# Inner activation rows at a stride of 2304 bytes, each shifted by its own 0 to 224 bytes

**Profiler page.** How to read it: one execution, slowest core, us unless ns; L and a number is a source line. 1 busy time by engine, 2 the same in 40 slices (tenths; PEclk the granted TensorE clock), 3 DMA queues, 4 the chain that set the end, 5 groups by cost and what they waited for, 6 DMA issues and landing times.

```text
span 2057.3 us, 26250 instructions
## 1 busy us (share of the span) xinstructions
PE 2013.4 (98%) x10148; PEld 1574.5 (77%) x10148; DVE 1135.5 (55%) x2020; ACT 867.9 (42%) x1381; POOL 917.4 (45%) x1157
## 2 busy tenths in 40 slices
PE   6999999999999999999999999999999999999998
PEld 2877676888888767768888888786776788888877
DVE  5366758988393579955522231466996543222235
ACT  4542434443233556784322222445578532222242
POOL 1344205876566325541555555302355155555540
PEclk9999999999999999999999999999999999999999
DMA  9034631322323211103333323322111332332331
GB/s 328 25 108 143 217 123 50 105 94 80 121 84 102 89 42 42 62 21 123 92 103 103 99 86 103 102 69 83 42 42 42 103 97 98 103 103 83 102 102 62
DMA packets 188299, 194.26 MB, mean 94 GB/s; under 512 B 8592, under 2 KB 184080, under 8 KB 187792
## 3 DMA queue, kind: packets, MB, share of 16 engines
q1 hardware_dynamic: 187600, 189.44, 28.5%
q10 hardware_dynamic: 576, 3.15, 0.4%
HBM read 190.48 MB, written 2.10 MB: 94 GB/s over the span
## 4 chain that ended last, share of the span: by engine, by line
PE 88%; DVE 6%; POOL 2%; ACT 2%; DMA 1%; issue 1%; SPq 0%; DVEq 0%; ACTq 0%; POOLq 0%
PE ps L808 20%; PE ps L810 20%; PE ps L809 20%; PE ps L827 3%; PE ps L829 3%; PE ps L828 3%; PE ps L855 2%; POOL wl L2900 1%; DVE mix L2512 1%; PE ps L844 1%; PE ps L845 1%; PE ps L846 1%; PE ps L1355 1%; PE ps L1428 1%; PE ps L1411 1%; PE ps L1374 1%
## 5 line engine op out<-in xcount | busy, mean ns | idle before, releaser
L2900 POOL TENSOR_TENSOR wl<-ring,wh 128x256 fp32r<-128x256 f32 x1008 | 754.2, 783 | 807.5 <-ACT wh L1465 807.2
L1465 ACT ACTIVATE wh<-ring 128x1024 fp32r<-128x1024 f32 (+1 forms) x298 | 309.0, 1044 | 311.1 <-PE ps L810 256.9
L808 PE MATMUL ps<-xh,wh 128*128 128x512 f32 (+1 forms) x976 | 383.1, 393 | 2.6 <-POOL wl L2900 2.6
L810 PE MATMUL ps<-xh,wl 128*128 128x512 f32 (+1 forms) x976 | 380.6, 390 | 0.0
L809 PE MATMUL ps<-xl,wh 128*128 128x512 f32 (+1 forms) x976 | 380.6, 390 | 0.0
L808 PE MATMUL ps<-acts,wh 128*128 128x512 f32 x880 | 343.5, 390 | 0.7 <-POOL wl L2900 0.4
L810 PE MATMUL ps<-acts,wl 128*128 128x512 f32 x880 | 342.4, 389 | 0.0
L809 PE MATMUL ps<-acts,wh 128*128 128x512 f32 x880 | 342.4, 389 | 0.0
L2512 DVE SCALAR_TENSOR_TENSOR mix<-ps,par,mix 128x441 f32<-128x441 f32 (+2 forms) x352 | 213.7, 687 | 29.3 <-ACT mix L1712 29.3
L808 PEld LDWEIGHTS ps<-xh,wh 128*128 128x128 f32 (+1 forms) x976 | 183.0, 188 | 47.0 <-issue 9.1
L810 PEld LDWEIGHTS ps<-xh,wl 128*128 128x128 f32 (+1 forms) x976 | 183.0, 187 | 39.4
(11 more groups left out here) (443 smaller groups left out, 3031.4 us busy)
## 6 DMA issues: line engine op xcount, KB each, us to landing
ring<-in_w_ff_dram SPq DMA_DIRECT2D x64, 1024.0 KB, 5.2
ring<-in_w_in_dram SPq DMA_DIRECT2D x28, 1024.0 KB, 5.0
ring<-in_ffn_w_up_dram SPq DMA_DIRECT2D x22, 1024.0 KB, 4.9
ring<-in_w_ada_dram SPq DMA_DIRECT2D x17, 1024.0 KB, 5.0
ring<-in_w_out_dram SPq DMA_DIRECT2D x12, 1024.0 KB, 5.1
ring<-in_ffn_w_down_dram SPq DMA_DIRECT2D x8, 1024.0 KB, 5.0
ring<-in_w_ple_gate_dram SPq DMA_DIRECT2D x8, 1024.0 KB, 5.0
early<-in_w_ada_dram SPq DMA_DIRECT2D x7, 1024.0 KB, 10.8
```

Source lines behind the costliest of these rows:

```text
L808: t.matmul(b[0:m, 0:n], s.hi[:, k, a:a + m], x2[0][:, k, :], start=k == ks[0], stop=False)
L810: i = t.matmul(b[0:m, 0:n], s.lo[:, k, a:a + m], x2[0][:, k, :], start=False, stop=k == ks[-1])
L1465: a.activation(s.hi[:, :, c], s.ap[:, :, c], ACT.Copy).then_inc(*up("hi", "hi", name, hf))
L2900: i = p.tensor_tensor(s.lo[:, k:k + 2, c], s.ap[:, k:k + 2, c], s.hi[:, k:k + 2, c].bitcast(F32), ALU.subtract)
```

**Timings so far.**

| quantity | before |
|---|---|
| median of 3 runs | 2058.86 us (2058.7 to 2059.43) |
| span of the profiled execution, first to last instruction | 2057.3 us |
| TensorE busy, as the profile models it | 2013.4 us, 98% |
| VectorE, ScalarE, GpSimd busy | 1135.5, 867.9, 917.4 us |
| share of TensorE in the chain that ended last | 88% |
| mean granted TensorE clock | 0.997 of full speed |

**Computes.**

```python
# first block, sequence 512, width 1024, inner width 2816
a = dwconv2d_grid(h @ w_up, conv_w, conv_b)
val, gate = split(a, 2)
y = (gelu(gate) * val) @ w_down
...
# second block, two layers, inner width 4096
h = h + concatenate([att, hm]) @ w_out
u = rms_norm(h, g_mlp) @ w_ff1
h = h + square(relu(u)) @ w_ff2
gate = sigmoid(rms_norm(h, g_ple) @ w_ple_gate + b_ple_gate)
h = h + gate * (p_i @ w_ple)
```

**Patch.**

`Rows` replaces the even `[p, j, t]` view. Row `j` of a high or low set now begins at `576 * j + m` words instead of `512 * j`, where `m` comes from the table `MORE`. The table has one list for high rows and one for low rows of each set, in words of 4 bytes. The four sets of 4096 words become sets of 4608 words, and the tiles that lie behind them in memory move up. No instruction, wait or size of an operand is added, removed or changed.

```diff
+MORE = {('f', 0): ([0, 0, 0, 0, 0, 0, 0, 0], [0, 4, 8, 12, 16, 20, 24, 28]),
+        ('f', 1): ([0, 0, 0, 0, 0, 0, 0, 0], [0, 1, 2, 3, 5, 6, 7, 10]),
+        (0, 0): ([0, 4, 8, 12, 16, 20, 24, 28], [0, 4, 8, 12, 16, 20, 24, 28]),
+        (0, 1): ([0, 32, 8, 40, 16, 48, 24, 56], [0, 32, 8, 40, 16, 48, 24, 56]),
+        (1, 0): ([0, 16, 0, 16, 0, 16, 0, 16], [16, 0, 16, 0, 16, 0, 16, 0]),
+        (1, 1): ([0, 4, 8, 12, 16, 20, 24, 28], [16, 20, 24, 28, 32, 36, 40, 44])}
...
+class Rows:
+    def __init__(self, t, o, more):
+        self.rows = [t[:, o + 576 * j + m:o + 576 * j + m + 512] for j, m in enumerate(more)]
+
+    def __getitem__(self, at):
+        return self.rows[at[1]]
...
-            acts = sb("acts", 16384, F32R, where=low)
-            U1 = [[acts[:, (2 * u + v) * 4096:(2 * u + v + 1) * 4096].rearrange("p (j t) -> p j t", j=8)
-                   for v in range(2)] for u in range(2)]
+            acts = sb("acts", 4 * 4608, F32R, where=low)
+            U1 = [[Rows(acts, (2 * u + v) * 4608, MORE["f", u][v]) for v in range(2)] for u in range(2)]
...
-                a0 = sb(f"acts{l}0", 8192, F32R, where=low)
+                a0 = sb(f"acts{l}0", 9216, F32R, where=low)
...
-                    a1 = sb(f"acts{l}1", 8192, F32R, where=high)
+                    a1 = sb(f"acts{l}1", 9216, F32R, where=high)
...
-            n.U = [[a[:, v * 4096:(v + 1) * 4096].rearrange("p (j t) -> p j t", j=8) for v in range(2)] for a in (a0, a1)]
+            n.U = [[Rows(a, 4608 * v, MORE[l, u][v]) for v in range(2)] for u, a in enumerate((a0, a1))]
```

**Forecast.** The prediction took TensorE, with matmuls starting back to back, to bound the kernel. With the inner-row step staying at 226.7 ns the sum was 0 us, giving 2059 us, with a range of 2050 to 2067 us.

**Effect.** The kernel now needs 0.64% more time.

The changed kernel takes 2071.78 us (2070.24 to 2071.83, 4 runs) where the kernel before takes 2058.78 us: 1.0064 times as long, with a 95% interval of 1.005 to 1.0078. That is 13.0 us slower.

What follows compares the result with a forecast made beforehand.

Steps and rivals of the forecast that it cites:

- the step of 2832 matmuls: TensorE matmuls reading inner rows, (880 + 64) x 3 = 2832: the step was expected to stay at 226.7 ns, change 0 us.
- equal steps over `xh`, `acts` and weight rows: Nine matmuls over `xh` and `xl`, and nine over `acts`, take 2.04 us each, so nothing ties the step to place.
- the fixed part of 13.3 ns: In each TensorE matmul, about 13.3 ns beside 106.7 ns per 256 columns; claimed the same for `acts`, `xh` and weight rows.
- odd places: Rows before all begin on round addresses, so the equal steps do not show odd ones; no size given.
- a slower end: Some 1,200 inner-row reads off 64-byte multiples double their fixed part: 16 us, about 2075 us; slower by over 0.2%, chance 0.17.
- a faster end: Inner-row matmuls' fixed part, from rows meeting at one memory place, vanishes: 38 us, about 2021 us; faster by over 0.2%, chance 0.15.

**Why the prediction was wrong.**

**What was measured, and its cause.** The change made the kernel 13.0 us slower, 2071.78 us against 2058.78 us. TensorE's mean step from one 512-column matmul over inner rows (the tiles of `acts`) to the next grew from 226.8 to 231.6 ns, and on 2832 such steps that is 13.5 us. The cause is where a moving row (the activations that stream through TensorE) begins, modulo 256 bytes, against where the weight rows that TensorE reads begin, modulo 256 bytes. With 512 moving columns and weight tiles of 128 columns, the step is 226.7 ns where the two agree; with one and the same disagreement for a whole set it was 229 to 238 ns. Two runs show it together. With rows 2304 bytes apart and no shift, every row at a multiple of 256 bytes like the weights, a kernel took 2057.5 us, the time of before (ratio 1.0003, 0.9994 to 1.0013). With the weights moved by 64 bytes, inner rows moved by 64 or 320 bytes had 226.7 to 227.4 ns, while inner rows that were not moved, and the products over `xh` and `xl` that no edit had touched, rose from 226.7 to 233.3 ns.

**Right: what bounds the kernel and what could change.** The prediction said that TensorE's back-to-back matmuls set the time, that nothing but the place of rows changes, and that the place could act only through the step of 2832 matmuls. So it was: with rows 2304 bytes apart and no shift the time was that of before, the counts of instructions are the same, the writers of the inner rows kept their durations (VectorE 693 ns for a low row where it took 692), and TensorE's idle time stayed within half a microsecond of before (span less busy time: 44.3 us after, 43.9 us before).

**Wrong: the step that failed.** The prediction took equal steps over `xh`, `acts` and weight rows, at different addresses, as evidence that the step doesn't depend on addresses, and put the change of the step at 0. But the inner rows, `xh`, `xl` and the split weights all lay at multiples of 256 bytes in the kernel before, so those rows compared one place with itself. Nor did the fixed part of 13.3 ns, which the prediction called the same for both lengths of row, test anything: it is what a straight line through two lengths leaves, and any two steps have such a line. The prediction noted that odd places were not seen and gave that no weight in its sum. In place of 0, the step grew by 4.8 ns.

**What the trace of the kernel before held.** One product there did read rows at another place. The context rows (`ctxr`) begin 192 bytes past a multiple of 256, and its weight rows at multiples of 256. Its steps have 256 moving columns; in the timeline of the kernel before:

```profile
81.27 0.28 PE L808 MATMUL ps<-ctxr,wh 128*128 128x256 f32 x1
...
83.97 0.28 PE L810 MATMUL ps<-ctxr,wl 128*128 128x256 f32 x1
```

23 steps take 2.70 us, and the mean of all such steps is 117.8 ns, where products of the same shape with both rows at multiples of 256 have 120 ns. So that trace did hold a sign that the step goes with the place. It showed a shorter step, though, and so neither the direction nor the size for 512 columns.

A product with weight tiles of 80 columns has longer steps over `xh` and `xl`:

```profile
710.16 0.40 PE L808 MATMUL ps<-xh,wh 128*80 128x512 f32 x1
...
715.51 0.40 PE L810 MATMUL ps<-xh,wl 128*80 128x512 f32 x1
```

23 steps take 5.35 us, 232.6 ns each. The place does not explain these: line 660 of the kernel lays split weight rows 256 words apart whatever their width, so weight rows and moving rows all begin at multiples of 256 bytes here too. With the weights moved by 64 bytes the mean of these steps fell to 230.3 ns. So places that agree give 226.7 ns with 128 columns of weights and not with 80; why is not shown.

**The rivals that the prediction named.** For a slower end it said that a row which does not begin on a multiple of 64 bytes delays its own matmul, about 1,200 times 13.3 ns, 2075 us. The time is near, the mechanism and both factors are not. A set whose rows begin only at multiples of 64 bytes rose to 230.9 ns, and a common shift of 128 bytes gave 233.1 ns. With only the low rows shifted by 4 bytes, the matmuls over unshifted high rows were longer too (231 and 232 ns). So not 1,200 of the matmuls pay 13.3 ns: 83% of the steps are longer than 227 ns, and the mean over all 2832 grew by 4.8 ns. That the time came out near was luck. For a faster end it said that the fixed part comes from rows that meet at the same place, with 38 us to gain. With 512 columns it is the other way: no arrangement of inner rows had a mean step below the 226.7 ns of places that agree.

**The range.** 2050 to 2067 us left out 2071.8 us. The range held small effects on either side of none; the price of one more clear effect on all 2832 matmuls, even a few ns, lies outside it.

**Legal places and separate ports.** Rows that start 4 bytes off are read, at 237.8 ns a step instead of 226.7. The Trainium skill, page "SBUF — State Buffer", section "Operand start alignment", lets an fp32 operand start at any multiple of 4 bytes and says of itself that this is about legality, not speed; the runs bear out the distinction. Moving the weights alone by 64 bytes took the products over `xh` from 226.7 to 233.3 ns, so in time the stream of weights and the stream of moving rows are not independent. The Trainium skill, page "TensorE: Matmul & The Clock Gate", section "Step-by-step: what each phase is for", describes two independent read ports, one for the moving operand and one for the weights; where that would let one expect no effect, the measurement decides.

**What stays open.** Which part of the path from memory to TensorE ties the two streams together is not shown by any run. Nor is there a rule for the size: a common shift of 64 bytes gave 228.9 ns and one of 4 bytes 237.8. Places that agree were tried with both rows at 0 and both at 64 bytes past a multiple of 256, and with moving rows 256 bytes further on; other common places are not shown.

**What to carry to other kernels.**

Where matmuls in this format, with 512 moving columns and 128 columns of weights, follow one another without a gap, let the moving rows and the weight rows begin at the same place modulo 256 bytes; padding between rows cost nothing where it kept to that (rows 2304 bytes apart). Before equal durations are taken as proof that something doesn't matter, look whether it varied at all among the rows compared, and search the trace for a product in which it did. Work out the addresses from the kernel before a longer step is put down to its place. A few ns on each of 2832 matmuls are 0.6% of the time when TensorE's step sets it.

**What the runs showed of the hardware that was not expected.**

- With 256 moving columns the sign is the other one. In the kernel before, products over the context rows, which begin 192 bytes past a multiple of 256, have steps of 117.8 ns, where those with both rows at multiples of 256 have 120 ns; with the weights moved by 64 bytes, the products whose moving rows are weights went from 120 to about 118 ns.
- The addresses alone do not fix the size. With only the low rows shifted, those of the second set of layer 0 by 128 bytes, one group of eight output blocks had steps of 228.9 ns on the mean and the next one that read this set, at the same addresses, 233.3 ns, each steady over its blocks.
- In the changed kernel single steps fall below the regular 226.7 ns (to 224 ns); each of those at 224 or 225 ns has a longer one beside it. No arrangement of 512-column rows had a mean below 226.7 ns.
